# Decode attention: differential keys by indirect gathers and block transposes on the vector engine

**Trace summary.** One profiled execution on the slowest core, in us unless ns is written; L12 is line 12 of the kernel. 1 busy time (PEld: TensorE's weight loads), 2 busy tenths in 40 slices (PEclk: granted clock), 3 DMA queues, 4 the chain that ended last, 5 costly groups with the idle time before them and its releaser, 6 DMA issues. The chain is left out here.

```text
span 1747.5 us, 31637 instructions
## 1 busy us (share of the span) xinstructions
PE 1623.6 (93%) x12648; PEld 1342.6 (77%) x12648; DVE 807.7 (46%) x1841; ACT 571.1 (33%) x1185; POOL 178.8 (10%) x269
## 2 busy tenths in 40 slices
PE   6999999998699997788998899999989999999997
PEld 4888888775487885567776676766667999999997
DVE  4576632115144416867666654554454442234322
ACT  4232212222132325656545432333333331123210
POOL 2000000002520000044322100000000000000000
PEclk9999999998799998989789989998989999999998
DMA  9854543343522035442231099999742344333321
GB/s 275 303 168 165 165 167 130 119 111 94 149 68 65 22 88 174 118 169 70 67 111 37 14 366 376 368 354 342 287 149 73 120 120 120 97 120 120 96 72 52
DMA packets 184201, 265.67 MB, mean 152 GB/s; under 512 B 35661, under 2 KB 115917, under 8 KB 183958
## 3 DMA queue, kind: packets, MB, share of 16 engines
q1 hardware_dynamic: 174934, 227.57, 39.8%
q0 software_dynamic: 6016, 25.34, 4.8%
q10 hardware_dynamic: 3136, 11.22, 1.7%
HBM read 241.01 MB, written 42.60 MB: 162 GB/s over the span
## 5 line engine op out<-in xcount | busy, mean ns | idle before, releaser
L648 PE MATMUL pj_ps<-all_hi,pj_xh 128*128 128x512 f32 x480 | 191.7, 399 | 1.5 <-DVE all_lo L536 1.5
L649 PE MATMUL pj_ps<-all_lo,pj_xh 128*128 128x512 f32 x480 | 190.1, 396 | 0.0
L650 PE MATMUL pj_ps<-all_hi,pj_xl 128*128 128x512 f32 x480 | 190.0, 396 | 0.0
L1427 ACT ACTIVATE pa_sc<-pa_sc,pa_nmax 128x32 f32<-128x32 f32 (+4 forms) x256 | 126.0, 493 | 123.1 <-DVE pa_nmax L1476 122.7
L2685 PE MATMUL fi_ps<-fi_fl,fi_wh 128*128 128x272 f32 x512 | 149.2, 291 | 0.0
L2686 PE MATMUL fi_ps<-fi_fh,fi_wl 128*128 128x272 f32 x512 | 148.4, 290 | 0.0
L2686 PE MATMUL fi_ps<-fi_th,fi_wl 128*128 128x272 f32 x512 | 148.3, 290 | 0.0
L2684 PE MATMUL fi_ps<-fi_fh,fi_wh 128*128 128x272 f32 x512 | 148.3, 290 | 0.0
L2684 PE MATMUL fi_ps<-fi_th,fi_wh 128*128 128x272 f32 x512 | 147.6, 288 | 0.7 <-DVE fi_tl L2486 0.7
L2685 PE MATMUL fi_ps<-fi_tl,fi_wh 128*128 128x272 f32 x512 | 147.2, 287 | 0.0
L2069 ACT ACTIVATE de_slot<-de_ps_t 128x512 f32<-128x512 f32 (+5 forms) x124 | 62.7, 513 | 171.1 <-PE de_ps_t L1903 82.2
(11 more groups left out here) (328 smaller groups left out, 3239.8 us busy)
## 6 DMA issues: line engine op xcount, KB each, us to landing
de_dv<-in_cache_diff SPq DMA_DIRECT2D x64, 512.0 KB, 10.4
all_big<-in_w_in SPq DMA_DIRECT2D x14, 2048.0 KB, 10.2
de_dk<-in_cache_diff SPq DMA_DIRECT2D x48, 512.0 KB, 9.1
all_big<-in_cache_nsa SPq DMA_DIRECT2D x64, 256.0 KB, 6.5
all_big<-in_w_up SPq DMA_DIRECT2D x16, 1024.0 KB, 5.6
all_big<-in_w_down SPq DMA_DIRECT2D x16, 1024.0 KB, 5.7
all_win<-in_cache_win SPq DMA_DIRECT2D x32, 256.0 KB, 7.6
all_dk<-in_cache_diff SPq DMA_DIRECT2D x16, 512.0 KB, 8.3
```

Source lines behind the costliest of these rows:

```text
L648: pe.matmul(ps[:, t, :], xh[:, k, xk], hi(k), start=k == 0, stop=False)
L649: pe.matmul(ps[:, t, :], xh[:, k, xk], lo(k), start=False, stop=False)
L650: ins = pe.matmul(ps[:, t, :], xl[:, k, xk], hi(k), start=False, stop=k == KT - 1)
L1427: nc.scalar.activation(tile, tile, ACT.Exp, scale=-1.0, bias=nmax[:, x.n % 6, a:a + 1], accum_out=x.sums[a]).then_inc(probs, 1)
```

**Starting point.**

| | us |
|---|---|
| median of 3 runs (lowest, highest) | 1751.35 (1736.52, 1757.66) |
| profiled execution | 1749.24 |
| its span | 1747.5 |
| TensorE busy in the span | 1623.6 (93%) |
| VectorE / ScalarE / GpSimd busy | 807.7 / 571.1 / 178.8 |
| mean granted TensorE clock | 0.951 of full speed |

**Computes.**

```python
s_diff = cache_diff_kv[l][page_table].reshape(DB, past_len, 2, DIFF_HEADS, DIFF_DV)
...
k_all = diff_all[:, :, 0].reshape(B, L, DIFF_HEADS, 2, DIFF_DD)
...
s1 = jnp.einsum('bqhd,bkhd->bhqk', q1b, k1).astype(jnp.float32) * scale + bias
s2 = jnp.einsum('bqhd,bkhd->bhqk', q2b, k2).astype(jnp.float32) * scale + bias
a = masked_softmax(s1, mask) - lam * masked_softmax(s2, mask)
return jnp.einsum('bhqk,bkhd->bqhd', a.astype(v.dtype), v)
```

**Patch.** The differential keys are no longer loaded by SyncE. GpSimd gathers them with four indirect DMAs for each page pair, which lay rows of 512 elements so that each block of 32 partitions holds a fixed part of the heads. VectorE turns the whole buffer in place in blocks of 32x32, and TensorE multiplies from the buffer itself with four groups of output partitions; its turns, the slots and the copies for these keys fall away. The new queries and new key rows of this attention are loaded in rows and turned by VectorE too, the queries a round ahead. SyncE's queue keeps only values, selected pages and windows. The copies that remain are dealt anew between ScalarE and VectorE, and the row numbers of the gathers are worked out once by GpSimd in the projection.

```diff
+def key_gather(nc, d, g, n):
+    rows = d["cache_diff"].rearrange("n p (x e) -> (n p x) e", e=CW)
+    for q in range(4):
+        nc.gpsimd.indirect_dma_start(key_tile(g.ahead.dk[n % KEY_PAGES])[:, q, :], None, rows,
+                                     bass.IndirectOffsetOnAxis(ap=g.key_rows[:, n, q:q + 1], axis=0)
+                                     ).then_inc(g.dk_in[n % KEY_PAGES], 16)
...
+            numbers = shared.page_ids[:].rearrange("p (i b k) -> p i b k", b=2, k=N_PAGES)
+            for b in range(2):
+                step(nc.gpsimd.tensor_scalar(own[:, b, :].rearrange("p (i k) -> p i k", k=N_PAGES), numbers[:, :, b, :],
+                                             place[:, 12 + b:13 + b], None, ALU.mult))
+            step(nc.gpsimd.tensor_tensor(own[:, 0, :], own[:, 0, :], own[:, 1, :], ALU.add))
+            for q in range(4):
+                nc.gpsimd.tensor_scalar(shared.key_rows[:, :, q], own[:, 0, :], place[:, 8 + q:9 + q], None, ALU.add
+                                        ).then_inc(shared.key_ids_ready, 1)
...
-        owner = ["act" if g % 2 == 0 else "dve" for g in range(N)]
-        for g in CHOOSE_AT:
-            for n, eng in ((1, "act"), (2, "act"), (3, "act"), (5, "dve"), (6, "dve"), (9, "act"), (10, "act")):
-                owner[g + n] = eng
+        on_pe = [kind not in ("dif", "dif_n") for _, kind, _, _ in STEPS]
+        turns = [sum(on_pe[:g + 1]) for g in range(N)]
+        owner = [("act" if turns[g] % 2 or kind in ("p_sel", "p_few", "p_win") else "dve") if on_pe[g] else None
+                 for g, (_, kind, _, _) in enumerate(STEPS)]
...
+        def keys_free(n):
+            i, k = divmod(n, N_PAGES)
+            return (scores_mm, NG * i + GROUP_OF["dif", k] + 1) if k % 4 == 3 else (keys_read, 6 * i + k - k // 4 + 1)
+
+        KEYS_AT = {max(AT[i, "dif", k, 0] - 4, AT[i, "dif_n", 0, 0] if k < KEY_PAGES else 0): [] for i in pairs for k in range(N_PAGES)}
...
-                for k in range(6):
+                for k in range(N_PAGES):
                     load_v(pages, i, k)
-                load_k(pages, i, 4)
-                load_v(pages, i, 6)
-                load_k(pages, i, 5)
-                load_v(pages, i, 7)
                 load_dv_new(i)
+                sp.wait_ge(qdb_ready, i + 1)
+                load_diff_queries(i + 1)
                 sp.wait_ge(nsa_mm, i + 1)
                 sel_load(sp, d, shared, following, range(0, 3))
                 load_new(i + 1)
-                load_k(pages, i, 6)
+                load_diff_rows(i + 1)
                 sel_load(sp, d, shared, following, range(3, 6))
                 load_new_v(i + 1)
-                load_k(pages, i, 7)
                 sel_load(sp, d, shared, following, range(6, 8))
                 win_load(sp, d, shared, i + 1)
-                for k in range(KEY_PAGES):
-                    load_k(following, i + 1, k)
...
         @block.gpsimd
         def _(pool):
+            def gather_keys(i, k):
+                n = N_PAGES * i + k
+                if n >= KEY_PAGES:
+                    pool.wait_ge(*keys_free(n - KEY_PAGES))
+                key_gather(nc, d, shared, n)
+
+            for k in range(KEYS_AHEAD, KEY_PAGES):
+                gather_keys(0, k)
             for i in pairs:
                 at = 2 * DEC_T * i + SEQ
+                for k in (4, 5):
+                    gather_keys(i, k)
+                if i:
+                    pool.wait_ge(diff_out, i)
+                    for b in range(2):
+                        store_diff(pool, i - 1, b)
+                for k in (6, 7):
+                    gather_keys(i, k)
                 pool.wait_ge(nsa_out, i + 1)
...
                 if i + 1 < PAIRS:
-                    pool.wait_ge(diff_out, i + 1)
-                    for b in range(2):
-                        store_diff(pool, i, b)
+                    for k in range(KEY_PAGES):
+                        gather_keys(i + 1, k)
...
-                elif kind == "dif":
-                    n = N_PAGES * i + k
-                    if m == 0:
-                        pe.wait_ge(dk_in[n % KEY_PAGES], 32 * (n // KEY_PAGES) + 32)
-                    for b in range(2):
-                        for x in range(2):
-                            c, h = 2 * b + x, m + 4 * x
-                            ins = pe.transpose(bank[:, P * c:P * (c + 1)], dk[n % KEY_PAGES][:, b, P * h:P * (h + 1)], ident[:])
...
+                        n, keys = P, key_tile(dk[(N_PAGES * i + k) % KEY_PAGES]).rearrange("p q (f j) -> p f q j", f=16)
...
+                    elif m == 0:
+                        if k in (0, 4) and NG * i + GROUP_OF[kind, k] > 1:
+                            pe.wait_ge(scored, NG * i + GROUP_OF[kind, k] - 1)
+                        pe.wait_ge(keys_turned, N_PAGES * i + k + 1)
+                    for h in range(4):
+                        ins = pe.matmul(bank[32 * h:32 * h + 32, at:at + n], qdb[:, i % 2, 4 * h + m, :], keys[:, 4 * h + m, :, :],
+                                        start=m == 0, stop=m == 3)
...
+                dve.wait_ge(dq_in, 128 * i + 128)
+                nc.vector.transpose(qdb[:, i % 2, :, :].rearrange("p f c -> p (f c)"), qd_rows[:]).then_inc(qdb_ready, 1)
+
+            def turn_keys(i, k):
+                n = N_PAGES * i + k
+                dve.wait_ge(dk_in[n % KEY_PAGES], 64 * (n // KEY_PAGES) + 64)
+                tile = dk[n % KEY_PAGES][:].rearrange("p b e -> p (b e)")
+                nc.vector.transpose(tile, tile).then_inc(keys_turned, 1)
...
+                for i, k in KEYS_AT.get(g, ()):
+                    turn_keys(i, k)
```

More of the change, by code:

```diff
@@ L139, in early @@
         self.gain = s.ctx_sb(ctx, "gain", [P, DV])
+        self.key_rows = s.ctx_sb(ctx, "key_rows", [P, PAIRS * N_PAGES, 4], I32)
 class Ahead:
@@ L159 @@
 KEY_PAGES, KEYS_AHEAD = 4, 1
-N_CONSTS = 14
+N_CONSTS = 22
 def constant_loads(sp, d, g):
@@ L171, in constant_loads @@
                      ).then_inc(g.consts_in, 16)
-        for j in range(2):
-            heads = slice(HEADS + 4 * j, HEADS + 4 * j + 4)
+        for h in range(4):
             for m in range(2):
-                at = rows.start + 32 * j + 16 * m
-                sp.dma_start(a.b_dif[at:at + 16, :], d["decb"][heads, :, 0:NCOL].rearrange("h t k -> (h t) k")
-                             ).then_inc(g.consts_in, 16)
+                at = 32 * h + 16 * b + 8 * m
+                sp.dma_start(a.b_dif[at:at + 8, :], d["decb"][HEADS + h:HEADS + DHEADS:4, :, 0:NCOL]).then_inc(g.consts_in, 16)
 def pair_rows(sp, d, g, i):
@@ L1279, in _ @@
             win_load(sp, d, shared, 0)
-            for k in range(KEYS_AHEAD):
-                key_load(sp, d, shared, shared.pages[0], 0, k)
             sp.wait_ge(o_sq, 1)
@@ L1302, in _ @@
             pool.wait_ge(combined, NH)
+            pool.wait_ge(shared.key_ids_ready, 4)
+            for k in range(KEYS_AHEAD):
+                key_gather(nc, d, shared, k)
             step = Chain(pool, pool_step)
@@ L1587, in decode_constants @@
             c[r, C_GROUP + ROWS * b + y] = float(x // (HPG * DEC_T) == y // (HPG * DEC_T) and y % DEC_T == t)
-        c[r, C_STACK + 32 * b + 16 * (x // 32) + x % 16] = 1.0
+        c[r, C_STACK + 32 * (r // 16 % 2) + 4 * (4 * (r // 4 % 2) + r // 32) + t] = 1.0
         c[r, C_ALL:C_ALL + 4] = [2 * (CMP_STRIDE * (r % CHUNKS_PER_PAGE) + 4 * s4 + r // 32) for s4 in range(4)]
         c[r, C_ALL + 4 + r % 32 // CHUNKS_PER_PAGE] = 2 * PAGE
+        c[r, C_ALL + 8:C_ALL + 12] = [4 * (32 * q + r % 32) + r // 32 % 2 for q in range(4)]
+        c[r, C_ALL + 12 + b] = 4 * PAGE
         c[r, C_IDX:C_IDX + N_SLC] = np.arange(N_SLC)
         c[r, C_WIN:C_WIN + DEC_T] = [NEG if j <= t else 0.0 for j in range(DEC_T)]
-        c[r, C_MAP + x // 16 % 2] = 1.0
+        c[r, C_MAP + r // 8 % 2] = 1.0
         g = h // HPG % 2
@@ L1644, in decode_attention @@
         dv = s.sb("dv", [P, 2, N_PAGES, DHEADS * DV])
-        FEW_ROWS, KEY_ROWS, VALUE_ROWS = (slice(x, x + DEC_T) for x in (0, 32, 64))
+        FEW_ROWS, VALUE_ROWS = (slice(x, x + DEC_T) for x in (0, 64))
         new_rows = s.sb("new_rows", [96, 2, DHEADS * P])
         sel_n, win_n = (new_rows[FEW_ROWS, x, :].rearrange("p (b e) -> p b e", b=2) for x in range(2))
-        dk_n, dv_n = new_rows[KEY_ROWS, :, :], new_rows[VALUE_ROWS, :, :]
+        dv_n = new_rows[VALUE_ROWS, :, :]
+        dk_n, qd_rows = s.sb("dk_n", [P, CW]), s.sb("qd_rows", [P, CW])
         vc = s.sb("vc", [P, KVW])
@@ L1724, in decode_attention @@
         NSA_AT = {AT[i, "p_win", 0, 0] + 4: i for i in pairs}
-        Q_STEP = {AT[i - 1, "p_win", 0, 0] + 14: i for i in range(1, PAIRS)}
+        Q_STEP = {AT[i - 1, "p_win", 0, 0] + 6: i for i in range(1, PAIRS)}
         QB_AT = after(Q_STEP, 1)
@@ L1773, in load_new, with load_diff_rows, load_diff_queries @@
                              ).then_inc(new_in, 16)
-                sp.dma_start(dk_n, split(d["diff_s"][new, 0:1024])).then_inc(new_in, 16)
+            def load_diff_rows(i):
```

(116 more changed lines are left out.)

47 lines of the change are left out of this document (23 added, 24 removed).

**After the run.** The kernel now needs 4.2% more time.

The changed kernel took 1820.95 us (median of 10 runs, 1804.47 to 1831.28) against 1748.03 us of the kernel before (median of 10 runs): a ratio of 1.0417, 95% interval 1.0377 to 1.0457. The profiled execution took 1827.15 us, its span is 1825.0 us and its mean granted clock 0.902.

A forecast was written before the change was run, and what follows sets the result against it. In the decode rounds TensorE and the DMA engines were taken as almost full, with the bytes unchanged; half of at most 18 us, 9 us, would be won, giving 1742 us (0.5% faster), range 1715 to 1774 us.

The forecast's parts named there:

- the pricing of the gathers: Decode rounds: 128 gathers of about 1.02 us of GpSimd, 131 us in all, fit in the rounds as a sum.
- TensorE loses 78 us of work: Decode rounds: 512 turns of key blocks leave TensorE, 58.9 + 19.1 = 78 us of busy time in some 250 us.
- at most 18 us are to be won: Decode, about 1,004 to 1,240 us: roughly 85 MB at 360 GB/s would take 218 us if queues stayed full at 390 GB/s.
- SyncE no longer stops for key buffers: Decode loads: SyncE's queue no longer stopping makes part of the at most 18 us likely; half, 9 us, expected.
- The way to the other side: Decode rounds: 2 KB rows and key-buffer chain add about 8 us each, TensorE's clock lower: 1783 us; slower by over 2%: 0.15.
- the chain of the key buffers: Each round, pages 4 to 7 await reading of 0 to 3; each costs 4.1 us GpSimd, 8 to 10 landing, 2.45 VectorE, then products.

**Why the prediction was wrong.**

**The main cause.** The kernel became 4.2% slower (1820.95 us against 1748.03, ratio 1.0417) because GpSimd issues the gathers of a key page pair in bursts of four and more, and while it does so TensorE's instruction stream stutters: it stands idle with no semaphore to wait for. Adding nothing but 124 such gathers, of 16 bytes a row and read by nobody, to the kernel before gave 1819.16 us (ratio 1.0434). Between 1,000 and 1,260 us, the decode rounds, TensorE then stood idle 34 us in 68 gaps that no semaphore explains, where the kernel before has none; over the whole execution such idle time grew by 48 us and TensorE's busy time by 17 us, of 70 us by which the span grew. Taking the gathers out of the changed kernel and loading the keys by SyncE over all 128 partitions, with its other parts left in (the keys then lie at other places than the products need), gave 1753.23 us (ratio 1.0056).

**The forecast of 1742 us (1715 to 1774), within 2%.** The step that failed is the pricing of the gathers. They were priced by GpSimd's own time alone, 128 gathers of about 1.02 us, and as this sum fits beside the rounds, their cost to the rounds was put at nothing. The 1.02 us were near (0.95 us of busy time each, though 1.25 us from start to start, so that four for a page pair take 4.7 us and not 4.1), but the cost falls on TensorE. With gathered keys and nothing else changed the kernel took 1816.35 us, 77 us more than the kernel before on the same chip (1739.51); with the tiny gathers added it was 74 us more (1819.16 against 1745.02). The row of 32 gathers in another stage, on which the price rested, gives the time of GpSimd alone. The sign was in the same trace, at TensorE: in that stage of the kernel before, GpSimd issues 32 gathers back to back from 425.5 to 466.2 us (16 of that row, 16 of another tile), and TensorE, which does 768 equal products there from 418.8 to 642 us, stood 15.5 us in 12 gaps that the profile puts down to "issue", where no semaphore is waited for, all between 447 and 471 us. The largest group of them (total us, times, longest):

```profile
PE cm_ph L1026 <- issue: 8.3, 6, 2.2
```

**TensorE loses 78 us of work, but the bytes stay, so at most 18 us are to be won.** This held. With plain loads over 128 partitions in place of the gathers TensorE was busy 71 us less in the decode stretch, and waited 70 us for turned keys instead. VectorE stood 40 us before those turns until keys landed, with the DMA engines at a share of 0.91; what the other 30 us hung on was not followed up. The time was 0.6% above the kernel before, not below it.

**SyncE no longer stops for key buffers, so the queues stay fuller, and half of the 18 us are won.** This missed. The DMA share of the decode stretch fell from 0.95 to 0.80. It fell to 0.79 as well when only the tiny gathers were added and SyncE loaded the keys as before, so it follows from a TensorE that is held up, whose progress releases the loads.

**The way to the other side, 1783 us.** The direction was named, with 8 us more for each round; a round grew by 19.7 us, from 64.4 to 84.1. The mechanism was not named: the growth was put down to rows of 2 KB, to the chain of the key buffers (gather, landing, turn, products) and to a lower clock. The clock did fall, from 0.93 to 0.64. But 16 turns of work added ahead of each page brought it to 0.84 and left the time at 1818.11 us, and with plain loads over 128 partitions the clock was 0.72 and the time 1753.23 us. In the decode stretch TensorE waited only 8 us for turned keys of cached pages and 9 us for turned new ones. Rows of 2 KB are no condition of such a loss either, as gathers of 16 bytes a row brought as much. And the same bytes gathered into the kernel before in rows of 4 KB, two gathers for a page pair in place of four, each still waiting for the turns of the page four before, gave 1748.50 us (ratio 1.0029).

**What stays open.** Three things changed together in the run with rows of 4 KB: the length of a row, the number of gathers (64 for 128) and the length of a burst (two and then a pause of about 1.1 us or more, for four in 4.7 us). The traces speak for the burst. With the keys gathered by fours and nothing else changed, 36 of 37 us of such gaps in decode open in the third or a later gather of a burst, or within 1.3 us behind it; with the tiny gathers added it is 42 of 45 us, in the changed kernel 52 of 64. And the run with rows of 4 KB has one burst of four in its rounds, which shows 0.9 us of such gaps at its fourth gather, against 1.2 us for a mean burst of four where all keys were gathered by fours, while its 26 pairs show 0.8 us together. How long a burst must be depends on more than its count: beside the 32 gathers of the other stage, where TensorE's products have 512 columns each, the first gap came 22 us after the first gather, and a burst of six at the start of decode shows none. Gathers of 2 KB rows spaced in time were not tried. Nor is it known by what way GpSimd's issue reaches TensorE. The transfers of instructions are no longer: between 1,000 and 1,260 us their packets took 0.90 us on average in the kernel before and 0.88 us in the one with only its keys gathered (how long they wait ahead of that is not in the trace). Beside the tiny gathers most gaps have none near, three of the 17 between 1,100 and 1,150 us. The Trainium skill, "Runtime: NRT & Kernel Launch", section "Instruction fetch mechanics", says that a sequencer fetches its next 16 KiB of instructions by a DMA queue of its own while it runs, and that crossing into the next is mostly hidden. The decode stretch of the kernel before agrees (no idle time put down to issue in 260 us); beside bursts of gathers TensorE's stream has gaps, and whether they have to do with the fetch is not shown. The Trainium skill, "DMA: Bandwidth & Descriptors", section "SWDGE vs HWDGE vs iDMA", says that GpSimd builds the descriptors of its DMAs in software and writes them to rings in SBUF, while those of SyncE come from dedicated hardware. The traces agree as far as they reach: GpSimd is busy 0.95 us with each gather, whether it moves 256 KB or 2 KB, and SyncE's plain loads over 128 partitions, in the kernel before and in the changed one, brought no such gaps in the stretch but one of 0.4 us. They show nothing of where GpSimd and TensorE meet.

**What to carry to other kernels.**

Price an indirect DMA not only by the time of GpSimd but by what runs beside it: look for idle time put down to issue inside runs of equal instructions of the busiest engine, which is a stall that no semaphore explains. Gather in rows as long as the data allow, so that bursts are short (here two gathers of 4 KB rows in place of four of 2 KB rows, for the same bytes, took the loss away). Where an engine loses nearly a third of its work (71 of 245 us here) and the bytes stay, expect it to wait for them. And test a part that moves work to an idle engine by adding that part alone, with almost no bytes and no reader, to the old kernel: here it showed the whole loss (1819.16 us) in one run.

**What the runs showed of the hardware.**

- Beside a burst of indirect DMAs of GpSimd, TensorE's instruction stream gets gaps: sixteen products took 2.7 us instead of 0.64 us after 3.5 us of back-to-back gathers, and 124 gathers of 16 bytes a row cost the kernel 74 us.
- The effect is far from proportional: 64 gathers in bursts of two gave a ratio of 1.0029 (interval 0.9999 to 1.0059), 128 for the same bytes, in bursts of four and more, 1.0437.
- A gather of 128 rows keeps GpSimd busy 0.95 us and comes 1.25 us after the one before it, with rows of 16 bytes, 2 KB or 4 KB alike.
- With the keys loaded into blocks of 32 partitions in rows of 2 KB, 256 KB a load, the DMA engines moved 213 GB/s at a share of 1.08; with the keys loaded over 128 partitions in rows of 4 KB, 512 KB a load, they moved 390 at 1.02.
